# Order of the rotary copies and of the sine product in the first attention layer

## The edit

In the stages unrolled on SyncE, the copies of a pair into `ROT` are issued before the weight load of the same unit instead of after it; this code serves both rotary layers. In the first layer (`in_a`) VectorE's sine product of a pair leaves `rotated`, which runs in the next step behind the even tile's eviction, and stands at the end of `behind`, right after the score evictions of the step in which the pair's tiles are evicted. In the second layer it stays in `rotated`.

```diff
                         if unit in forget_at:
                             forget_rows(forget_at[unit])
-                        load(g, s, 0, unit - RING + 1, unit % RING)
                         if unit in rotations:
                             rotate(*rotations[unit])
+                        load(g, s, 0, unit - RING + 1, unit % RING)
...
-                def rotated(j):
+                def sine(j):
 
                     pair = ROPE_PAIRS * list(FUSED).index(name) + j
                     rot = ROT[:, 2 * (pair % 2):2 * (pair % 2) + 2, :]
                     dve.wait_ge(rot_in[pair % 2], 64 * (pair // 2 + 1))
                     nc.vector.tensor_tensor(rot, rot, rope_s[:].unsqueeze(1).broadcast_to([P, 2, TOK]),
                                             ALU.mult).then_inc(sin_done, 1)
+
+                def rotated(j):
+
+                    pair = ROPE_PAIRS * list(FUSED).index(name) + j
+                    rot = ROT[:, 2 * (pair % 2):2 * (pair % 2) + 2, :]
+                    if name != "in_a":
+                        sine(j)
                     dve.wait_ge(sin_done, pair + 1)
                     dve.wait_ge(cos_done, pair + 1)
                     nc.vector.tensor_tensor(Z[:, 2 + 2 * j:4 + 2 * j, :], turned, rot, ALU.add).then_inc(roped, 1)
...
                     for u in evicted(name, p - 1):
                         if u["diff"]:
                             sub_low(u)
+                    if name == "in_a" and 0 <= p + LAG[name] - 1 < ROPE_PAIRS:
+                        sine(p + LAG[name] - 1)
                 return between, behind
```

## The program it belongs to

```python
def _apply_rope(x, cos, sin):
    half = HEAD_DIM // 2
    ...
    xf = x.astype(jnp.float32)
    x1, x2 = xf[..., :half], xf[..., half:]
    return jnp.concatenate([x1 * c - x2 * s, x2 * c + x1 * s], axis=-1).astype(x.dtype)
...
            z = h @ a_w_in[i]
            ...
            q = _apply_rope(q, cos, sin)
            k = _apply_rope(k, cos, sin)
            ...
            o_self = _diff_attention(q, k, v, lam, lam_init, a_subln[i])
            o_mem = _memory_attention(qm, mem, a_mem_norm[i], a_w_mem_kv[i])
```

## Baseline

| quantity | value |
|---|---|
| median time | 1162.64 us |
| profiled execution, its own time | 1163.67 us |
| its span in the trace | 1161.9 us |
| TensorE busy | 1145.3 us (99%) |
| VectorE busy | 929.8 us (80%) |
| ScalarE busy | 776.4 us (67%) |
| GpSimd busy | 303.9 us (26%) |
| granted TensorE clock | full speed in all slices |
| VectorE's sine products (both layers) | 12, median 684 ns |
| copies into `ROT` | 48, median 2.0 us to landing |

### Its profile

How to read it: one execution, slowest core, us unless ns; L and a number is a source line. 1 busy time by engine, 2 the same in 40 slices (tenths; PEclk the granted TensorE clock), 3 DMA queues, 4 the chain that set the end, 5 groups by cost and what they waited for, 6 DMA issues and landing times.

```text
span 1161.9 us, 25126 instructions
## 1 busy us (share of the span) xinstructions
PE 1145.3 (99%) x8192; PEld 1053.2 (91%) x8192; DVE 929.8 (80%) x1508; ACT 776.4 (67%) x1437; POOL 303.9 (26%) x313
## 2 busy tenths in 40 slices
PE   9999999999999999999999999999999999999998
PEld 8988999999998999999999889999889978999987
DVE  6888899867678899967759879998566877898953
ACT  7766766645566676655468878888456666888842
POOL 3230333200012233221203305564000210555500
PEclk9999999999999999999999999999999999999999
DMA  8654566666645466666653445565645734555562
GB/s 316 200 156 137 179 199 201 198 209 192 213 153 161 143 208 202 202 207 208 201 180 132 145 161 185 202 203 197 217 142 198 237 128 144 189 205 196 195 218 100
DMA packets 64055, 216.64 MB, mean 186 GB/s; under 512 B 7776, under 2 KB 10992, under 8 KB 63984
## 3 DMA queue, kind: packets, MB, share of 16 engines
q1 hardware_dynamic: 63808, 215.17, 56.3%
q10 hardware_dynamic: 176, 0.54, 0.1%
HBM read 211.47 MB, written 1.06 MB: 183 GB/s over the span
## 4 chain that ended last, share of the span: by engine, by line
PE 86%; DVE 6%; ACT 3%; DMA 1%; issue 1%; POOL 1%; DVEq 0%; SPq 0%; ACTq 0%; POOLq 0%
PE bank L830 16%; PE bank L827 9%; PE bank L832 7%; PE bank L833 7%; PE bank L834 7%; PE bank L699 4%; PE bank L701 4%; PE bank L700 4%; PE bank L750 4%; PE bank L752 4%; PE bank L751 4%; DVE w_lo L1664 2%; PE bank L986 2%; PE bank L969 2%; PE bank L628 2%; PE bank L634 1%
## 5 line engine op out<-in xcount | busy, mean ns | idle before, releaser
L1195 ACT CAST w_hi<-raw 128x1024 fp32r<-128x1024 f32 x386 | 403.4, 1048 | 247.3 <-PE bank L830 101.3
L1664 DVE TENSOR_TENSOR w_lo<-raw,w_hi 128x1024 fp32r<-128x1024 f32 x386 | 507.5, 1324 | 69.9 <-ACT w_hi L1195 69.9
L832 PE MATMUL bank<-h,w_hi 128*128 128x256 f32 x672 | 185.4, 276 | 0.0
L833 PE MATMUL bank<-h,w_hi 128*128 128x256 f32 x672 | 184.8, 275 | 0.0
L834 PE MATMUL bank<-h,w_lo 128*128 128x256 f32 x672 | 184.8, 275 | 0.0
L830 PE MATMUL bank<-h,w_hi 128*128 128x512 f32 x448 | 150.5, 382 | 0.0
L830 PE MATMUL bank<-a,w_hi 128*128 128x512 f32 x434 | 142.9, 382 | 0.0
L827 PE MATMUL bank<-h,w_lo 128*128 128x256 f32 x512 | 129.8, 274 | 0.5 <-DVE h L1746 0.2
L832 PEld LDWEIGHTS bank<-h,w_hi 128*128 128x128 f32 x672 | 129.0, 192 | 0.3
L833 PEld LDWEIGHTS bank<-h,w_hi 128*128 128x128 f32 x672 | 129.0, 192 | 0.1
L834 PEld LDWEIGHTS bank<-h,w_lo 128*128 128x128 f32 x672 | 129.0, 192 | 0.0
(11 more groups left out here) (253 smaller groups left out, 2705.5 us busy)
## 6 DMA issues: line engine op xcount, KB each, us to landing
raw<-in_w_up_sb SPq DMA_DIRECT2D x44, 512.0 KB, 4.2
raw<-in_w_up_fox SPq DMA_DIRECT2D x44, 512.0 KB, 4.2
raw<-in_w_up_a SPq DMA_DIRECT2D x32, 512.0 KB, 4.2
raw<-in_w_down_a SPq DMA_DIRECT2D x32, 512.0 KB, 4.6
raw<-in_w_up_b SPq DMA_DIRECT2D x32, 512.0 KB, 3.5
raw<-in_w_down_b SPq DMA_DIRECT2D x32, 512.0 KB, 4.7
raw<-in_w_in_sb SPq DMA_DIRECT2D x24, 512.0 KB, 3.5
raw<-in_w_in_fox SPq DMA_DIRECT2D x24, 512.0 KB, 4.4
```

The costliest lines, as they stand in the source:

```text
L832: nc.tensor.matmul(dst, w_hi[:, slot, w], in_turns(src_hi[:, at + k, :]), start=begin, stop=False)
L833: nc.tensor.matmul(dst, w_hi[:, slot, w], in_turns(src_lo[:, at + k, :]), start=False, stop=False)
L1195: nc.scalar.copy(w_hi[:, slot, 0:k * P], raw[:, slot, 0:k * P]).then_inc(hi_ready, 1)
L1664: nc.vector.tensor_tensor(w_lo[:, slot, 0:k * P], raw[:, slot, 0:k * P], w_hi[:, slot, 0:k * P].bitcast(f32), ALU.subtract).then_inc(lo_re ...
```

## Timing with the edit

The edit cost 0.53% of the run time.

With the change the kernel takes 1168.9 us (median of 5 runs, 1167.84 to 1169.99), beside 1162.8 us for the kernel before on the same chip. The ratio is 1.0053 with a 95% interval of 1.0042 to 1.0063: 6.1 us slower. The profiled execution took 1169.8 us, its span is 1168.0 us, against 1161.9 us before.

The account below looks back on a forecast made before the run. The prediction took TensorE as running almost without a gap, with VectorE's order up to the probabilities on its path. Six pairs' net delays, together 4.4 us, on the kernel before's 1162.8 us gave 1167.0 us, range 1164.4 to 1169.4 us.

Parts of the forecast that it names:

- VectorE's stretch up to the probabilities: From even tile's eviction to normalised probabilities; TensorE's transposes wait up to 0.5 us, so delays reach TensorE nearly one to one.
- The copies are there 3.84 us after their first issue: First layer's pair copies: SyncE needs 2.4 us to issue four; the one waiting sine product began 3.84 us after first issue.
- forecast loss of 4.4 us: Net delays of the six first-layer pairs, about -0.1, 0.8, 0.4, 1.2, 0.9 and 1.3 us, together 4.4 us.
- the rule: A first-layer step's net delay is the copies' landing less the even eviction's old start; the 0.7 us product is saved later.
- The other half: Copies issued ahead of the weight load: claimed no change, the load some microseconds later but still well ahead of its cast.
- The strongest way to the other side: Copies land before score evictions finish; six steps save up to 0.7 us each, about 1159 us; chance of over 0.2% faster 0.07.

## Review

### Why the prediction was right

The prediction was slower, 1167.0 us; measured were 1168.9 us. The main cause is the one it named: the sine product, moved ahead of the even tile's eviction, waits for copies that SyncE has only just begun to issue, and VectorE stands still for 10.6 us in six steps, of which 6.1 us reach the end. With the product at the same place but without the wait, the loss was gone (1161.98 us).

**VectorE's stretch up to the probabilities is on the path, nearly one to one.** Right. In the trace the transposes' longest wait for the probabilities rose from 0.5 to 2.5 us, the steps of the first layer from 8.0 to 8.5 us to 9.1 to 10.1 us, and once the last pair is through nothing is lost or won back. The loss of 6.1 us is smaller than the 10.6 us of waiting mainly because 3.0 us of it had been idle time before: VectorE's waits for TensorE's tiles fell from 4.4 to 1.4 us. That leaves 7.6 us more waiting, of which most reaches the end. The 0.7 us of the product itself only moved.

**It is the wait, not the work and not the loads.** With the product alone moved the kernel took 1168.86 us, the whole loss; with the copies alone moved ahead of the load 1162.94 us, no difference (1162.85 us before). With the product at the new place but on operands that need no copy, it took 1161.98 us: product and place kept, loss gone. With the same bytes in two copies instead of four, VectorE waited 4.3 us instead of 10.6 us and the kernel took 1163.57 us.

**The copies are there 3.84 us after their first issue.** This is the term that was mis-sized: it gave a forecast loss of 4.4 us, where 6.1 us were measured. It was taken from the single product in the trace before that had waited for its copies. For three of the six pairs it held (3.88, 3.89 and 3.96 us); for the other three it took 4.96, 4.41 and 5.06 us. Those three took SyncE 3.54, 2.99 and 3.64 us to issue instead of 2.41 us, longer by just as much. The signs of it were in the trace before, where two of the first layer's six sets took 3.29 and 2.84 us to issue, at no cost as nobody waited. The extra 1.12, 0.57 and 1.22 us make 2.9 us, which takes the forecast loss of 4.4 us to 7.3 us. Of the 1.2 us between that and the measured loss 0.7 us is a difference of this one execution, whose first copies were issued at 49.33 us instead of 50.03 us. The rest is small: with the landings as measured the rule (landing less the old start of the eviction) gives the last three pairs 1.2, 2.1 and 1.3 us, and the steps that they stand in grew by 1.14, 1.97 and 1.29 us. So the forecast was near for the right reason, and only its landing time was too short.

**The other half changes nothing.** Right in the time, too sure in its reason. The load was said to come still well ahead of its cast; in fact two casts waited 1.2 and 0.9 us for it with only the copies moved. VectorE needs those casts later (in the trace of the whole change the cast that had waited longest, 2.2 us, was done at 75.6 us, and VectorE took it up at 77.2 us), so the time stayed within 0.9992 and 1.0011 of before.

**The strongest way to the other side, 1159 us.** It assumed that the copies land before the score evictions are over, and they did not. Even without any wait the gain would have been smaller than the 3.6 us it claimed: the run without the wait came out at 1161.98 us, 0.9 us under the kernel before, with an interval for the ratio that just includes 1. A step gave back at most the 0.2 us between 7.98 and 7.78 us, for then TensorE no longer waited for VectorE.

The Trainium skill says on "DMA: Bandwidth & Descriptors", in the section "Rules for kernel authors", to issue a transfer early, compute, and wait for its semaphore late. This case's traces agree: in the kernel before the waiting instruction stood a tile's eviction and a low part later, and waited for none of the six sets.

### What to carry to other kernels

An instruction moved into an idle gap of its engine gains only if its operands are there by then; read from the trace when they land, and count from the first issue, with every issue of the set, to the last landing. Such a wait also holds up the instructions behind it that do not need the transfer: here the even tile's eviction, which needs no copy, stood behind a wait of up to 2.85 us. A latency that nobody waits for costs nothing in the old trace, its spread included; once it is on the path the spread costs time, so its largest value in the trace belongs into the range.

### What the runs showed of the hardware

- A copy within the on-chip memory took SyncE 0.5 to 0.6 us to issue, whether of 32 rows (four in 2.41 us) or of 64 rows (two in 1.11 us). One of 32 rows landed 2.0 us after its issue (median; 1.9 to 3.3 us), one of 64 rows after 2.4 us (2.2 to 3.3 us). So with the same bytes in half as many copies the set was there sooner, 2.91 instead of 3.89 us after its first issue. The Trainium skill gives on "DMA: Bandwidth & Descriptors", in the section "Anatomy of one DMA — SWDGE (gpsimd) path", a fixed cost of about 2.0 us per transfer, stated for another engine's transfers. The 2.0 us of the copies of 32 rows here, the moving of their bytes included, are about as much.
- Single issues took 1.0 to 1.8 us instead of 0.59 us, in two or three of the first layer's six sets in each trace, with the weight loads ahead of the copies or behind them: always in the first and the third set, and with the whole change in the fifth too. In all six traces a transfer of instructions (one packet, about 0.02 MB, on a queue for instructions) began while each of these 13 sets was being issued; of the 21 sets without such a transfer none was long. Two sets with one were issued in the usual time, but their last copy landed late, among them the set of two copies that took 3.80 us instead of 2.91 us. This points at the loading of instructions as what holds SyncE and its copies up; no run tested it.
- With the copies on the path the runs spread more: 1167.84 to 1169.99 us with the whole change and 1162.01 to 1165.59 us with two copies, against 1162.22 to 1163.60 us for 25 runs of the kernel before and 1161.51 to 1162.48 us without the wait. With the copies issued earlier but off the path it was 1162.55 to 1164.45 us.
